# Sliding-window attention of a fused decoder layer: the second two tiles' scores placed behind the first two tiles' turns, and one session of value products

## The chip, the cores and the metric

The kernel runs on one core of one Trainium2 chip. The metric is the time of one execution on the device in microseconds; a lower time is better. The kernel before was run three times for its time, and once more with a profile.

## What is computed

The layer takes 2048 tokens of width 1024 in fp32. It adds a mixer, a cross attention over a memory of 256 rows, and an MLP with the square of a ReLU. The change touches the mixer, and in it the sliding attention:

```python
hn = rms_norm(h, norm1_g[l])
hq, hf, hi, hg, sq, sk, sv = jnp.split(hn @ w_in[l], split_points, axis=-1)
y_hg = hgrn2_group(hq, hf, hi, hg, ...)          # 4 heads of 128, a gated recurrence in chunks of 64
y_sw = swa_group(sq, sk, sv, positions, ...)     # 8 query heads of 64, 2 key heads
h = h + jnp.concatenate([y_hg, y_sw], axis=-1) @ w_out[l]

def swa_group(q, k, v, positions, q_norm_g, k_norm_g, sinks):
    ...
    s = jnp.einsum('bnqhgd,bnkhd->bnhgqk', qb, kw) * (SW_HEAD_DIM ** -0.5)   # 128 queries, 256 keys
    s = jnp.where(valid[None, :, None, None], s, -jnp.inf)                   # causal, window of 128
    m = jnp.maximum(jnp.max(s, axis=-1, keepdims=True), sink)
    p = jnp.exp(s - m)
    denom = jnp.sum(p, axis=-1, keepdims=True) + jnp.exp(sink - m)
    o = jnp.einsum('bnhgqk,bnkhd->bnqhgd', p / denom, vw)
```

## The kernel before

**Blocks and panels.** The mixer works through four blocks of 512 tokens. For each block the projection by `w_in` is cut into weight panels. A panel has three products, `make n part` (lines 1573 to 1583 on TensorE), each of 8 matmuls of 128x512: the activations and weights are split into a high and a low half, parts 0 and 1 of a panel come out as alternating `hi,whi` and `lo,whi` matmuls and part 2 as eight `hi,wlo` matmuls. `take n` copies the result of a panel out of PSUM on ScalarE (L1135 to L1167).

**One list of steps for every engine.** `mixer_steps` writes a list of steps, `MIX_STEPS`, in one order for all engines. Each engine walks it in order and issues its own instructions for each step, if it has any, waiting on semaphores (`a_sc`, `a_s`, `a_pn`, `a_tr`, `a_pt` and others). So an instruction that waits holds everything behind it on its engine. The last block walks `LAST_STEPS`, which is the same list without the steps that prepare a next block, and with five steps put in by hand (L249 to L253): three parts of a cross-attention product (`cross_make`), the copy of its weights (`cross_second`), and the closing of the last gated head (`hg_end`).

**An attention part.** `attend(t)` (L189 to L200) gives the steps of attention pair t, which holds two query heads. There are four pairs for a block, and each has four tiles (a tile is one of the two heads, for two query blocks of 128). The steps of a tile:

- `scores`. TensorE makes scores for two tiles at once, on the even one (L1709, 8 matmuls of 64x256); the odd one issues nothing. VectorE reads a tile from PSUM, adds the mask and takes the maximum (L1515, two instructions and two reads of the accumulator). ScalarE makes the exponentials (L1253, two, and L1257).
- `scale`. VectorE adds the sink's term, takes the reciprocal and scales (L1527 to L1532).
- `turn`. TensorE transposes the scaled tile into the one PSUM bank `TURN` (L1721, 4 matmuls). ScalarE copies it to `pT` (L1265). A turn waits for the tile's scaling and for the copy of the turn before.
- `pv`. TensorE multiplies by the values (L1735), 8 matmuls on each odd tile for the two tiles so far.
- `att_out`. ScalarE copies the pair's result (L1271).

**What the attention is woven into.** `weave` (L110) puts the groups of a second list behind numbered groups of a first one; the numbers stand in `PLACES`. Into the groups of `attend(t)` it weaves the end of the gated head before (`hg_tail`: `hg_total`, `hg_end`, places "tail"), then three panels (places "pair"), then the steps that make the next head's decays (`gates`: `spans_join` on VectorE at L1378 to L1400, `spans_end` on VectorE at L1409 to L1416 and on ScalarE at L1210 and L1211; places "gates"). `with_out_gate` puts `out_gate` (ScalarE's exponentials at L1217 to L1222) behind the last turn of pairs 0 to 2 and its end behind `att_out`. `hg_end` (L1457, L1460) applies the gated head's norm on VectorE. Behind a pair stands the next gated head, `hg`, whose first step `hg_transpose` is L1625 on TensorE, with its state products (L1639), its reading of the state (L1670) and two panels of its own.

Of the kernel before, what the change touches and what calls it, by code (L numbers as in the profile page):

```python
# [26 lines left out]
P = 128  # L27
# [7 lines left out]
QT = TB // P  # L35
HEADS = 4
# [41 lines left out]
ATT = [(t, q) for t in range(SW_PAIRS) for q in range(QT)]  # L78
# [75 lines left out]
def mixer_steps():  # L154


    def rotated(n):
        return [[("sw_norm", n)], [("sw_root", n)], [("sw_rotate", n)]]

    def hg(h, beside):  # L160


        norm, root, rotate = rotated(beside)
        gates = [[("gate_start", h + 1)], [("gate_forget", h + 1)]]
        out = [[("out_gate", h)], [("out_gate_end", h)]]
        yield [("hg_transpose", h)]
        yield [("hg_scores", h, 0)]
        yield [("hg_scores", h, 1)]
        yield [("hg_delta", h)]
        yield norm  # L170
        yield [("hg_state", h)]
        yield [("hg_scores", h, 2)]
        yield root
        yield [("hg_o", h, 0)]
        yield from [out[0]] if h == 0 else [gates[0]] if h + 1 < HEADS else []
        yield [("hg_scores", h, 3)]
        yield [("hg_o", h, 1)]
        yield rotate + [("sw_halves",)] * (h == 0)
        yield from [out[1]] if h == 0 else [gates[0]] if h + 1 == HEADS else []
        yield [("hg_o", h, 2)]  # L180
        yield gates[1] if h else gates[0]
        yield [("hg_o", h, 3)]
        yield [("hg_square", h)]
        yield from [gates[1]] if h == 0 else []

    def hg_tail(h):
        return [[("hg_total", h)], [("hg_end", h)]]

    def attend(t):  # L189
        yield []  # L190
        for n in range(QT + 3):
            if n < QT:
                yield [("scores", t * QT + n)]
            if 0 <= n - 1 < QT:
                yield [("scale", t * QT + n - 1)] + [("turn", t * QT + n - 2)] * (n > 1)
            if n == QT + 1:
                yield [("turn", t * QT + n - 2)]
            if n >= 3:
                yield [("pv", t * QT + n - 3)]
        yield [("att_out", t)]  # L200

    def with_out_gate(steps, h):
        steps = list(steps)
        last = steps.index([("turn", h * QT - 1)])
        return steps[:last + 1] + [[("out_gate", h)]] + steps[last + 1:] + [[("out_gate_end", h)]]

    def each(kind):
        return [[(kind, k)] for k in range(KT)]

    yield from weave(hg(0, 0), panels(("sw_v", 0), ("sw_q", 0), ("hg_f", 1)), PLACES["head 0"])  # L210
    yield from weave([[("sw_values",)]] + hg_tail(0) + [[("sw_keys",)]] + rotated(1),
                     panels(("hg_q", 1)), PLACES["keys"])
    for h in range(1, HEADS + 1):
        attention = weave(attend(h - 1), hg_tail(h - 1) if h > 1 else [], PLACES["tail"])
        attention = weave(attention, panels(("hg_v", h), ("hg_g", h), ("sw_q", h) if h < NEXT else ("sw_k", h)), PLACES["pair"])
        attention = weave(attention, gates(h)[2:], PLACES["gates"])
        if h < HEADS:
            attention = with_out_gate(attention, h)
        yield from weave(attention, [[("norm_root", 0)]] if h == 2 else [], PLACES["root"])
        if h + 1 < HEADS:  # L220
            head = weave(hg(h, h + 1), panels(("hg_f", h + 1), ("hg_q", h + 1)), PLACES["head"])
            if h == 1:
                yield from weave(head, each("norm_square"), PLACES["squares"])
            else:
                yield from weave(head, each("norm_apply"), PLACES["apply"])
        elif h < HEADS:
            yield from weave(hg(h, h + 1), each("norm_split") + list(panels(("hg_f", NEXT), ("hg_q", NEXT))), PLACES["head 3"])
# [19 lines left out]
_end = LAST_STEPS.index(("hg_total", HEADS - 1)) + 1  # L247
LAST_STEPS[_end:] = [s for s in LAST_STEPS[_end:] if s != ("hg_end", HEADS - 1)]
_first = (SW_PAIRS - 1) * QT  # L249
for _step, _front in ((("cross_make", 0), ("scale", _first)), (("hg_end", HEADS - 1), ("scores", _first + 3)),  # L250
                      (("cross_make", 1), ("scores", _first + 3)), (("cross_make", 2), ("pv", _first)), (("cross_second",), ("pv", _first))):
    LAST_STEPS.insert(LAST_STEPS.index(_front), _step)
BEFORE_NORM = sum(s in RMS for s in MIX_STEPS[:MIX_STEPS.index(("norm_root", 0))])  # L253

# [502 lines left out]
def mixer(nc, block, sems, sh, xT, w_mix, rope_d, y_d, w_cross, lows_d):  # L757
# [17 lines left out]
    with ExitStack() as ctx:  # L775
# [50 lines left out]
        pT = sb("pT", [P, QT, TB])  # L826
# [61 lines left out]
        h_y = signal("hg_normed", HEADS)  # L888
# [17 lines left out]
        a_pt = signal("probabilities_copied", NA)  # L906
# [636 lines left out]
        def _(pe):  # L1543
# [65 lines left out]
            def turn(blk, steps):  # L1609
                for step in steps:  # L1610
# [73 lines left out]
                    elif kind == "sw_norm":  # L1684
                        n = step[1]
                        pe.wait_ge(copied.sem, copied.at(blk, panel_at("sw_q", n - 1) if n else panel_at("sw_k", 0)))
                        if n == 0:
                            total(blk, step, c("ones64"), hsq[:, n % 2, :])
                        else:
                            tile_totals(blk, step, hsq[:, n % 2, :])  # L1690
                    elif kind == "scores":
                        a = step[1]
                        t, q = ATT[a]
                        if q % 2:
                            continue
                        if q == 0:

                            pe.wait_ge(h_pr.sem, h_pr.at(blk, (t + 1) * NCH // 2 - 1))
                            pe.wait_ge(s_qk.sem, s_qk.at(blk, 1 + t))
                            pe.wait_ge(st_ok.sem, st_ok.at(blk, (t + 1) * (NCH + 1) - 1))  # L1700
                            if t == 0:
                                pe.wait_ge(v_ok.sem, v_ok.at(blk, 0))
                                pe.wait_ge(k_in.sem, k_in.at(blk, 0))
                        else:
                            pe.wait_ge(a_s.sem, a_s.at(blk, a - 2))
                        for i in range(2):
                            for odd in range(2):
                                rows = slice(odd * SW_D, (odd + 1) * SW_D)
                                last = pe.matmul(SCORE[(a + odd) % 3][:, i * 2 * P:(i + 1) * 2 * P],  # L1709
                                                 qk[rows, t % 2, (q + i) * P:(q + i + 1) * P],  # L1710
                                                 ksw[rows, t // 2, (q + i) * P:(q + i + 2) * P], start=True, stop=True)
                                if i:
                                    last.then_inc(a_sc.sem, 1)
                    elif kind == "turn":
                        a = step[1]
                        pe.wait_ge(a_pn.sem, a_pn.at(blk, a))
                        if ATT[a][1]:
                            pe.wait_ge(a_pt.sem, a_pt.at(blk, a - 1))
                        for kt in range(2):
                            for i in range(2):  # L1720
                                last = pe.transpose(TURN[:, (2 * kt + i) * P:(2 * kt + i + 1) * P],  # L1721
                                                    s_sb[:, a % 3, i, kt * P:(kt + 1) * P], c("ident"))
                        last.then_inc(a_tr.sem, 1)
                    elif kind == "pv":
                        a = step[1]
                        t, q = ATT[a]
                        if q % 2 == 0:
                            continue
                        if q == 1:
                            pe.wait_ge(h_y.sem, h_y.at(blk, t))  # L1730
                        pe.wait_ge(a_pt.sem, a_pt.at(blk, a))
                        for tq in (q - 1, q):
                            for kt in range(2):
                                for odd in range(2):
                                    last = pe.matmul(OUT[odd * SW_D:(odd + 1) * SW_D, tq * P:(tq + 1) * P],  # L1735
                                                     vsw[:, tq + kt, t // 2 * SW_D:(t // 2 + 1) * SW_D],
                                                     pT[:, q - 1 + odd, (2 * kt + tq - q + 1) * P:(2 * kt + tq - q + 2) * P],
                                                     start=kt == 0, stop=kt == 1)
                                    if tq == q and kt:
                                        last.then_inc(a_o.sem, 1)  # L1740

            pe.wait_ge(s_xhi, KT)
# [1607 lines left out]
```

## Time and profile before

| | |
|---|---|
| time, median of three runs | 2658.15 us (2656.53 to 2660.71) |
| the profiled execution's own time | 2651.37 us |
| its span | 2649.6 us |
| mean granted clock of TensorE | 0.984 of full speed |
| TensorE (PE) busy | 2512.9 us |
| VectorE (DVE) busy | 1732.5 us |
| ScalarE (ACT) busy | 1138.2 us |
| mixer with its four blocks of attention | some 100 to 960 us of the span |

The span runs from the first to the last instruction of the profiled execution; the time has 1.8 us more around it. Busy shares are averages over the mixer, the cross attention and the MLP, so a stage has to be read for itself. Granted clock 1.00 is TensorE's 2.4 GHz level, 0.50 its 1.2 GHz level.

### The profile page before, as it was taken

What the parts mean: (1) busy time and instruction counts of PE and PEld (TensorE: products, weight loads), DVE (VectorE), ACT (ScalarE), POOL (GpSimd) and SP (SyncE); (2) the same over time, 40 slices, a digit from 0 to 9 for tenths busy, and PEclk for the clock granted to TensorE, in tenths of its full rate; (3) what the DMA queues carried; (4) which work ended last, traced back from release to release, by engine and by line L of the source; (5) the groups of instructions that cost most, each with busy time, mean ns of one, the idle gap of its engine ahead of it and who ended that gap; (6) DMA issues with size and microseconds to landing.
All of it is one profiled execution on the core that took longest, in us unless ns stands there. A gap on an engine that the chain in (4) does not pass through costs nothing.

```text
span 2649.6 us, 40212 instructions
## 1 busy us (share of the span) xinstructions
PE 2512.9 (95%) x14110; PEld 2028.1 (77%) x14110; DVE 1732.5 (65%) x3014; ACT 1138.2 (43%) x2164; POOL 892.6 (34%) x1018
## 2 busy tenths in 40 slices
PE   7898989899899899989998999999999999999999
PEld 5676767677667677868777888878888888888887
DVE  6678667657766747566656776787666354556665
ACT  5465455555555535644655322342223323323331
POOL 1333100000000055347424766747665222222222
PEclk9999999999999899999999999999999999999999
DMA  4432433343353343164224334323244953444664
GB/s 184 150 115 88 174 118 113 118 163 107 102 186 120 115 166 109 53 241 170 72 94 157 108 131 167 128 96 126 97 137 167 304 167 104 143 133 147 209 187 143
DMA packets 186562, 371.67 MB, mean 140 GB/s; under 512 B 13936, under 2 KB 79984, under 8 KB 183664
## 3 DMA queue, kind: packets, MB, share of 16 engines
q1 hardware_dynamic: 181200, 359.51, 40.6%
q10 hardware_dynamic: 5152, 9.51, 1.0%
q8 instruction: 114, 1.87, 0.3%
q14 instruction: 96, 0.79, 0.1%
HBM read 286.71 MB, written 79.89 MB: 138 GB/s over the span
## 4 chain that ended last, share of the span: by engine, by line
PE 75%; DVE 11%; ACT 6%; issue 5%; DMA 2%; POOL 1%; ACTq 0%; SPq 0%; DVEq 0%; POOLq 0%
PE bank L3264 8%; PE bank L3266 8%; PE bank L3268 8%; PE bank L3244 6%; PE bank L3241 6%; PE bank L3240 6%; PE bank L1573 5%; PE bank L1576 4%; PE bank L1583 4%; PE bank L2189 3%; PE bank L2190 3%; PE bank L2194 3%; PE bank L1656 2%; PE bank L2241 1%; PE bank L2220 1%
## 5 line engine op out<-in xcount | busy, mean ns | idle before, releaser
L478 POOL TENSOR_TENSOR wlo<-raw,whi 128x256 fp32r<-128x256 f32 x372 | 321.3, 895 | 1082.7 <-ACT whi L1180 610.5
L1573 PE MATMUL bank<-hi,whi 128*128 128x512 f32 x704 | 298.8, 424 | 2.7 <-ACT whi L1176 1.3
L1576 PE MATMUL bank<-lo,whi 128*128 128x512 f32 x704 | 283.7, 403 | 0.0
L3264 PE MATMUL bank<-hi,whi 128*128 128x512 f32 x896 | 275.9, 389 | 0.0
L3268 PE MATMUL bank<-hi,wlo 128*128 128x512 f32 x896 | 275.9, 389 | 0.0
L3266 PE MATMUL bank<-lo,whi 128*128 128x512 f32 x896 | 275.9, 389 | 0.0
L3056 DVE TENSOR_TENSOR lo<-h,hi 128x1024 fp32r<-128x1024 f32 x80 | 125.1, 1563 | 172.8 <-ACT hi L2820 172.8
L2751 POOL TENSOR_TENSOR wlo<-h,whi 128x256 fp32r<-128x256 f32 x160 | 126.3, 814 | 300.7 <-ACT whi L2812 300.7
L2189 PE MATMUL bank<-hi,whi 128*128 128x512 f32 x504 | 208.6, 414 | 11.1 <-DVE h L2082 6.4
L2190 PE MATMUL bank<-lo,whi 128*128 128x512 f32 x504 | 197.9, 393 | 0.0
L3264 PEld LDWEIGHTS bank<-hi,whi 128*128 128x128 f32 x896 | 168.2, 188 | 34.9
L3266 PEld LDWEIGHTS bank<-lo,whi 128*128 128x128 f32 x896 | 168.2, 188 | 34.9
L3268 PEld LDWEIGHTS bank<-hi,wlo 128*128 128x128 f32 x896 | 168.2, 188 | 34.9
L2733 POOL TENSOR_TENSOR wlo<-raw,whi 128x256 fp32r<-128x256 f32 x166 | 148.3, 919 | 122.5 <-ACT whi L2761 114.9
L1583 PE MATMUL bank<-hi,wlo 128*128 128x512 f32 x704 | 186.5, 407 | 0.0
L2812 ACT ACTIVATE whi<-h 128x512 fp32r<-128x512 f32 x80 | 50.6, 632 | 289.1 <-PE bank L3268 274.2
L1573 PEld LDWEIGHTS bank<-hi,whi 128*128 128x128 f32 x704 | 137.7, 196 | 42.2 <-issue 11.0
L2733 POOL TENSOR_TENSOR m_xlo<-raw,m_xhi 128x256 fp32r<-128x256 f32 x174 | 164.5, 978 | 0.0
L1576 PEld LDWEIGHTS bank<-lo,whi 128*128 128x128 f32 x704 | 138.1, 196 | 29.8 <-issue 3.2
L1583 PEld LDWEIGHTS bank<-hi,wlo 128*128 128x128 f32 x704 | 129.8, 190 | 36.5 <-issue 10.2
L2761 ACT ACTIVATE whi<-raw 128x512 fp32r<-128x512 f32 x87 | 54.5, 628 | 224.9 <-DMA raw<-w_mlp 181.9
L3240 PE MATMUL bank<-hi,whi 128*128 128x512 f32 x348 | 136.1, 391 | 1.7 <-issue 1.7
(387 smaller groups left out, 5600.3 us busy)
## 6 DMA issues: line engine op xcount, KB each, us to landing
h<-hidden_scratch SPq DMA_DIRECT2D x96, 512.0 KB, 4.1
raw<-w_mix SPq DMA_DIRECT2D x88, 512.0 KB, 4.0
raw<-w_cross SPq DMA_DIRECT2D x64, 512.0 KB, 3.5
raw<-w_mlp SPq DMA_DIRECT2D x64, 512.0 KB, 4.7
wlo<-mixer_lows_scratch SPq DMA_DIRECT2D x60, 512.0 KB, 3.7
hidden_scratch<-hT SPq DMA_DIRECT2D x116, 256.0 KB, 2.1
h<-w_mlp SPq DMA_DIRECT2D x112, 256.0 KB, 2.9
mixer_lows_scratch<-wlo SPq DMA_DIRECT2D x22, 512.0 KB, 2.9
```

Source lines behind the costliest of these rows:

```text
L478: last = pool.tensor_tensor(wlo[:, i, cols], raw[:, i, cols], whi[:, i, cols].bitcast(F32), ALU.subtract)
L1573: pe.matmul(out, w, hi[:, k, :], start=k == 0, stop=False)
L1576: pe.matmul(out, w, lo[:, k, :], start=False, stop=False)
L1583: last = pe.matmul(out, wlo[:, i % 2, k * P:(k + 1) * P], hi[:, k, :], start=False, stop=k == KT - 1)
L2189: pe.matmul(out, w, hi[b][:, k, :], start=k == 0, stop=False)
L2190: pe.matmul(out, w, lo[b][:, k, :], start=False, stop=False)
L2733: last = pool.tensor_tensor(lo_tile[:, cols], source(half, n, w)[:, cols], hi_tile[:, cols].bitcast(F32), ALU.subtract)
L3240: pe.matmul(acc, hi_tile[:, cols], parts(half, m, k)[0], start=k == 0, stop=False)
L3241: pe.matmul(acc, hi_tile[:, cols], parts(half, m, k)[1], start=False, stop=False)
L3264: pe.matmul(down_bank(i)[:], wh[:, cols], xh[:, i % 2, :], start=K == 0, stop=False)
L3266: pe.matmul(down_bank(i)[:], wh[:, cols], xl[:, i % 2, :], start=False, stop=False)
L3268: last = pe.matmul(down_bank(i)[:], wl[:, cols], xh[:, i % 2, :], start=False, stop=K == KD - 1)
```

## The change

`attend(t)` now writes its steps out: the scores of tiles 0 and 1, their scaling, their turns, then the scores of tiles 2 and 3, their scaling, their turns, then one `pv` step for the whole pair, then `att_out`. It yields 13 groups where it yielded 15, and `PLACES` is as it was, so the panels, `hg_tail` and the gates stand behind groups of the same numbers but of other content. On TensorE `pv` is one session of 16 matmuls, which waits for the head's norm (`h_y`) and for the last tile's copy. Of the hand-placed steps of the last block, `hg_end` stands ahead of the third tile's scores, `cross_make` 1 ahead of the second turn, `cross_make` 2 and `cross_second` ahead of the third turn. Lines of the changed file lie 3 higher up to `pv`, and 1 lower behind it.

```diff
@@ -187,16 +187,19 @@
         return [[("hg_total", h)], [("hg_end", h)]]
 
     def attend(t):
+        first = t * QT
         yield []
-        for n in range(QT + 3):
-            if n < QT:
-                yield [("scores", t * QT + n)]
-            if 0 <= n - 1 < QT:
-                yield [("scale", t * QT + n - 1)] + [("turn", t * QT + n - 2)] * (n > 1)
-            if n == QT + 1:
-                yield [("turn", t * QT + n - 2)]
-            if n >= 3:
-                yield [("pv", t * QT + n - 3)]
+        yield [("scores", first)]
+        yield [("scores", first + 1)]
+        yield [("scale", first)]
+        yield [("scale", first + 1), ("turn", first)]
+        yield [("turn", first + 1)]
+        yield [("scores", first + 2)]
+        yield [("scores", first + 3)]
+        yield [("scale", first + 2)]
+        yield [("scale", first + 3), ("turn", first + 2)]
+        yield [("turn", first + 3)]
+        yield [("pv", t)]
         yield [("att_out", t)]
 
     def with_out_gate(steps, h):
@@ -247,8 +250,8 @@
 _end = LAST_STEPS.index(("hg_total", HEADS - 1)) + 1
 LAST_STEPS[_end:] = [s for s in LAST_STEPS[_end:] if s != ("hg_end", HEADS - 1)]
 _first = (SW_PAIRS - 1) * QT
-for _step, _front in ((("cross_make", 0), ("scale", _first)), (("hg_end", HEADS - 1), ("scores", _first + 3)),
-                      (("cross_make", 1), ("scores", _first + 3)), (("cross_make", 2), ("pv", _first)), (("cross_second",), ("pv", _first))):
+for _step, _front in ((("cross_make", 0), ("scale", _first)), (("hg_end", HEADS - 1), ("scores", _first + 2)),
+                      (("cross_make", 1), ("turn", _first + 1)), (("cross_make", 2), ("turn", _first + 2)), (("cross_second",), ("turn", _first + 2))):
     LAST_STEPS.insert(LAST_STEPS.index(_front), _step)
 BEFORE_NORM = sum(s in RMS for s in MIX_STEPS[:MIX_STEPS.index(("norm_root", 0))])
 
@@ -1722,21 +1725,17 @@
                                                     s_sb[:, a % 3, i, kt * P:(kt + 1) * P], c("ident"))
                         last.then_inc(a_tr.sem, 1)
                     elif kind == "pv":
-                        a = step[1]
-                        t, q = ATT[a]
-                        if q % 2 == 0:
-                            continue
-                        if q == 1:
-                            pe.wait_ge(h_y.sem, h_y.at(blk, t))
-                        pe.wait_ge(a_pt.sem, a_pt.at(blk, a))
-                        for tq in (q - 1, q):
+                        t = step[1]
+                        pe.wait_ge(h_y.sem, h_y.at(blk, t))
+                        pe.wait_ge(a_pt.sem, a_pt.at(blk, (t + 1) * QT - 1))
+                        for tq in range(QT):
                             for kt in range(2):
                                 for odd in range(2):
                                     last = pe.matmul(OUT[odd * SW_D:(odd + 1) * SW_D, tq * P:(tq + 1) * P],
                                                      vsw[:, tq + kt, t // 2 * SW_D:(t // 2 + 1) * SW_D],
-                                                     pT[:, q - 1 + odd, (2 * kt + tq - q + 1) * P:(2 * kt + tq - q + 2) * P],
+                                                     pT[:, tq // 2 * 2 + odd, (2 * kt + tq % 2) * P:(2 * kt + tq % 2 + 1) * P],
                                                      start=kt == 0, stop=kt == 1)
-                                    if tq == q and kt:
+                                    if tq % 2 and kt:
                                         last.then_inc(a_o.sem, 1)
 
             pe.wait_ge(s_xhi, KT)
```

In TensorE's order for the end of pair 1 the second scores (L1709), the turns (L1721) and the value products (L1735) stood so before, between panel parts (L1573, L1576, L1583):

```order
L1709 MATMUL bank<-ksw,qk 128x256 x4
L1583 MATMUL bank<-hi,wlo 128x512 x8
...
L1721 MATMUL bank<-con,s_sb 128x128 x4
...
L1721 MATMUL bank<-con,s_sb 128x128 x4
L1583 MATMUL bank<-hi,wlo 128x512 x8
L1721 MATMUL bank<-con,s_sb 128x128 x4
L1735 MATMUL bank<-pT,vsw 64x128 x8
L1721 MATMUL bank<-con,s_sb 128x128 x4
L1735 MATMUL bank<-pT,vsw 64x128 x8
L1625 MATMUL bank<-con,vT 128x128 x4
```

and now (the lines are 3 higher):

```order
L1724 MATMUL bank<-con,s_sb 128x128 x4
L1586 MATMUL bank<-hi,wlo 128x512 x8
...
L1724 MATMUL bank<-con,s_sb 128x128 x4
L1712 MATMUL bank<-ksw,qk 128x256 x4
...
L1586 MATMUL bank<-hi,wlo 128x512 x8
L1724 MATMUL bank<-con,s_sb 128x128 x8
L1734 MATMUL bank<-pT,vsw 64x128 x16
L1628 MATMUL bank<-con,vT 128x128 x4
```

The second scores moved from ahead of the first turn to behind the second one; two panel parts are left between them and the third turn. Turns 3 and 4 of the pair follow each other, and all the value products follow them.

In VectorE's order behind `hg_end` (L1457 and L1460) the reading of scores (L1515), a join (L1392 to L1399) and the scaling (L1527 to L1532) stood so before:

```order
L1460 TENSOR_TENSOR h<-h,gate 128x512
L1515 ISA s_sb,stat<-bank,con,nsink,qr 128x256
...
L1392 TENSOR_TENSOR h<-h,span 128x16x2x8
...
L1527 TENSOR_TENSOR stat<-stat 128x2
...
L1532 TENSOR_SCALAR s_sb<-s_sb,stat 128x256 x2
L1515 ISA s_sb,stat<-bank,con,nsink,qr 128x256
...
L1392 TENSOR_TENSOR h<-h,span 128x8x2x16
```

and now:

```order
L1463 TENSOR_TENSOR h<-h,gate 128x512
L1530 TENSOR_TENSOR stat<-stat 128x2
...
L1535 TENSOR_SCALAR s_sb<-s_sb,stat 128x256 x2
...
L1395 TENSOR_TENSOR h<-h,span 128x16x2x8
...
L1518 ISA s_sb,stat<-bank,con,nsink,qr 128x256
...
L1395 TENSOR_TENSOR h<-h,span 128x8x2x16
...
L1518 ISA s_sb,stat<-bank,con,nsink,qr 128x256
```

Behind `hg_end` the scaling of tile 1 now comes first; the readings of tiles 2 and 3 stand one join later, with a join between them.

In ScalarE's order for the end of pair 1 the copies of turns (L1265), `spans_end` (L1210, L1211), `take` (L1166, L1167) and `out_gate` (L1217 to L1222) stood so before:

```order
L1265 ACTIVATE pT<-bank 128x512
...
L1210 ACTIVATE kend<-h 128x8x32
L1211 ACTIVATE qdec<-h 128x8x32
L1265 ACTIVATE pT<-bank 128x512
...
L1166 ACTIVATE tn<-bank,vec 128x512
L1167 ACTIVATE hsq<-bank 128x512
L1265 ACTIVATE pT<-bank 128x512
...
L1217 ACTIVATE eg<-gate 128x512
...
L1271 ACTIVATE h<-bank 128x512
```

and now:

```order
L1213 ACTIVATE kend<-h 128x8x32
L1214 ACTIVATE qdec<-h 128x8x32
L1268 ACTIVATE pT<-bank 128x512 x2
...
L1220 ACTIVATE eg<-gate 128x512
...
L1169 ACTIVATE tn<-bank,vec 128x512
L1170 ACTIVATE hsq<-bank 128x512
L1274 ACTIVATE h<-bank 128x512
```

The two copies of `spans_end` now stand ahead of the copies of both last turns, and `out_gate` ahead of the `take` (`tn`, `hsq`).

## Rows read from the trace of the kernel before

**Rows 1.** The page, busy time of each engine, its share and instructions.

```profile
PE 2512.9 (95%) x14110; PEld 2028.1 (77%) x14110; DVE 1732.5 (65%) x3014; ACT 1138.2 (43%) x2164; POOL 892.6 (34%) x1018
```

**Rows 2.** Waits of PE: who waited for what; us in total, times, longest.

```profile
PE bank L1735 <- ACT pT L1265: 11.0, 16, 0.7
...
PE bank L1721 <- ACT pT L1265: 8.6, 7, 2.2
```

**Rows 3.** Timeline of PE, pair 1, block 2: start, us, instruction, shapes, [idle before <-releaser].

```profile
626.30 0.40 PE L1573 MATMUL bank<-hi,whi 128*128 128x512 f32 x1
...
630.03 1.14 PE L1709 MATMUL bank<-ksw,qk 64*128 64x256 f32 x8
...
631.10 2.11 PE L1583 MATMUL bank<-hi,wlo 128*128 128x512 f32 x8
...
634.86 0.60 PE L1721 MATMUL bank<-con,s_sb 128*128 128x128 f32 x4
635.21 0.48 PE L1573 MATMUL bank<-hi,whi 128*128 128x512 f32 x1
...
641.00 0.66 PE L1721 MATMUL bank<-con,s_sb 128*128 128x128 f32 x4
642.34 1.09 PE L1735 MATMUL bank<-pT,vsw 128*64 128x128 f32 x16 [0.69 <-ACT pT L1265]
643.37 0.66 PE L1625 MATMUL bank<-con,vT 128*128 128x128 f32 x4
```

**Rows 4.** Timeline, block 2, pair 0: first scores on PE, first reading on DVE.

```profile
569.15 1.13 PE L1709 MATMUL bank<-ksw,qk 64*128 64x256 f32 x8 [1.52 <-issue]
...
570.44 0.54 DVE L1515 CUSTOM_DVE_ANT_0 s_sb<-bank,con,nsink 128x256 f32<-128x256 f32 x1 [0.38 <-issue]
```

**Rows 5.** Timeline of DVE, pair 1, block 2, from the fourth tile's reading on.

```profile
635.69 0.55 DVE L1515 CUSTOM_DVE_ANT_0 s_sb<-bank,con,nsink 128x256 f32<-128x256 f32 x1 [1.31 <-PE bank L1721]
...
636.62 0.42 DVE L1392 TENSOR_TENSOR h<-h,span 128x256 f32<-128x256 f32 x1
...
637.70 0.15 DVE L1527 TENSOR_TENSOR stat<-stat 128x2 f32<-128x2 f32 x1
...
638.62 0.42 DVE L1414 TENSOR_TENSOR kend<-h,span 128x256 f32<-128x256 f32 x1
...
639.29 0.15 DVE L1527 TENSOR_TENSOR stat<-stat 128x2 f32<-128x2 f32 x1
```

**Rows 6.** Timeline of ACT, pair 1, block 2, exponentials of the fourth tile to the last copy.

```profile
636.74 0.51 ACT L1253 ACTIVATE s_sb<-s_sb,stat 128x256 f32<-128x256 f32 x1 [0.57 <-DVE stat L1515]
...
637.93 0.57 ACT L1265 ACTIVATE pT<-bank 128x512 f32<-128x512 f32 x1
638.41 0.40 ACT L1210 ACTIVATE kend<-h 128x256 f32<-128x256 f32 x1
638.71 0.40 ACT L1211 ACTIVATE qdec<-h 128x256 f32<-128x256 f32 x1
...
640.58 0.68 ACT L1166 ACTIVATE tn<-bank,vec 128x512 f32<-128x512 f32 x1
...
641.69 0.60 ACT L1265 ACTIVATE pT<-bank 128x512 f32<-128x512 f32 x1
```

**Rows 7.** Pair 2, block 2: its window (us, busy of PE, PEld, DVE, ACT, POOL, clock), timeline rows.

```profile
671.76:690.60 18.84, 16.81 (x107) 12.91 (x105) 15.00 (x53) 14.04 (x36) 0.00 (x0) 1.00 0.49 163
...
679.98 0.54 DVE L1515 CUSTOM_DVE_ANT_0 s_sb<-bank,con,nsink 128x256 f32<-128x256 f32 x1
...
694.23 1.16 PE L1639 MATMUL bank<-vtok,ktok 64*128 64x128 f32 x16 [0.76 <-ACT ktok L1232]
```

**Rows 8.** Long waits of PE in the timeline, and the clock granted behind the first.

```profile
613.76 0.34 PE L1670 MATMUL bank<-qdec,st 128*64 128x64 f32 x4 [2.82 <-DVE hs L1450]
...
614.00:617.50 3.50, 3.50 (x23) 2.81 (x20) 3.40 (x6) 0.60 (x1) 0.00 (x0) 0.55 0.02 5
...
786.53 1.14 PE L1709 MATMUL bank<-ksw,qk 64*128 64x256 f32 x8 [2.53 <-issue]
```

## The prediction

> **What bounds the kernel now.** I read the page first, then the waits of TensorE (PE), then the timelines of PE, VectorE (DVE) and ScalarE (ACT) through one attention part, last the clock granted after long waits. The page has PE busy for 95% of the span [rows 1]: each microsecond in which PE stands idle, or works at half clock, is the kernel's. The reader is to see in the waits what attention costs PE today: 11.0 us in 16 waits of the value products for the copy `pT`, and 8.6 us in 7 waits of a turn for the copy of the turn before, the longest 2.2 [rows 2].
>
> An attention part, called pair t (t = 0 to 3), has four tiles, 0 to 3, and runs four times (blocks 0 to 3), woven into three weight panels whose parts (8 matmuls of 512 columns) keep PE busy while DVE and ACT make the softmax. In the timeline of pair 1 in block 2, two parts run from 626.30 to 630.03 (3.73 us), the second scores take 1.07, two more parts 3.76 (631.10 to 634.86), a turn 0.35, and the last products start 1.34 after the last turn begins, which holds a wait of 0.69; the pair ends at 643.37, 17.07 us after the two parts began [rows 3]. The second scores start 11 us before the last turn: PE asks early for what it needs late.
>
> **The change part by part.** No arithmetic is added or removed; DVE, ACT and the DMA queues issue the same work. What moves:
>
> *1. The second scores go behind the second turn, two panel parts later.* I call their new start on PE zero and follow tiles 2 and 3 in the order in which DVE and ACT now issue them.
> - DVE reads the scores 1.29 after PE starts them (569.15 to 570.44) [rows 4]. Reading a tile takes 0.93 (635.69 to 636.62), the join that stands between the two tiles 1.08 (to 637.70); so tile 3 is read at 1.3 + 0.93 + 1.08 + 0.93 = 4.24. Scaling tile 2 takes 0.92 (to 638.62): ready at 5.16. `spans_end` takes 0.67 (to 639.29) and scaling tile 3, as long as tile 2, comes after it: ready at 6.76 [rows 5].
> - ACT starts a tile's exponentials 0.12 after DVE has read it and needs 1.19 (636.74 to 637.93): 5.55 for tile 3. Its two copies of `spans_end` take 0.70 and stand ahead of the copy of the turned tile 2: 6.25. A copy holds the queue for 0.48: 6.75 [rows 5, 6].
> - PE has the scores (1.07) and the two parts that are left (3.76): 4.83. It waits for tile 2 until 5.2, turns it (0.35), waits until 6.8 for the copy and for tile 3, turns that, starts the products 1.34 later, at 8.15, and ends them 2.06 later (2 x 1.03, 642.34 to 643.37) [rows 3]: 10.2.
>
> In front of zero stand two parts, a turn, two parts, a turn: 3.73 + 0.35 + 3.76 + 0.35 = 8.2. Together 18.4 against 17.07: **+1.3 us** for a pair of this form. Bounds: if the chain were hidden, the pairs would lose a bare copy (0.69) and gain back today's waits of turns, about nothing; if each of the three hand-overs to PE came 0.3 later than I read, +2.2.
>
> *2. All products in one session.* Their work is the same. The first session used to cover ACT's copy of turn 2; now PE sees that copy bare, as it does today between turn 3 and the products. This is in the 18.4 (from 5.55 to 6.8).
>
> *3. Steps that change their place against ACT.* The exponentials of the output gate now come ahead of the panel's `take`, so the two `take` instructions (1.11 us, 640.58 to 641.69 [rows 6]) no longer stand in a gap between two turns but in line, ahead of `att_out` and the copies of the next head. After pairs 0, 1 and 3 panel parts of that head hide this; after pair 2 there are none, and PE waits 0.76 for `ktok` already [rows 7]. There it costs up to 1.1.
>
> By pair:
> - Pair 1, four blocks: +1.3 each, 5.2.
> - Pair 2: in the first three blocks DVE is late from applying the norm. It ends `hg_end` at 679.98, so tile 1 would be scaled by 680.9, and PE, ready at 671.76 + 3.73 + 0.35 + 3.76 = 679.6, waits 1.3 at the second turn: 18.4 + 1.3 = 19.7 against 18.84, +0.9 [rows 7]. The 1.1 of ACT is longer and decides. In block 3 no norm is applied and the pair is as pair 1. 3 x 1.1 + 1.3 = 4.6.
> - Pair 3, three blocks, as pair 1: 3.9.
> - Pair 0, four blocks: three parts, not two, stand behind the second scores, and one behind the last turn. So the bare copy only moves, from before the products to before the last turn. But the first turn, two parts earlier, comes upon a tile that is just being scaled. I take +0.4 each, 1.6; bounds nothing and a whole scaling, 0.92 [rows 5].
> - Pair 3 of the last block has no panels, only the three parts of `cross_make`. There PE has its longest wait of a turn today, 2.2 [rows 2], and will wait about as long for tiles 2 and 3, which stand behind `hg_end`. Nothing, bounds -1 and +1.
>
> Sum of the waits: 5.2 + 4.6 + 3.9 + 1.6 = **15.3 us**.
>
> *4. PE's clock.* After the wait of 2.82 that ends at 613.76, the clock granted from 614.0 to 617.5 is 0.55 of full speed, nearly all of it the 1.2 GHz level: 0.45 x 3.5 = 1.6 us lost. After the wait of 2.53 that ends at 786.53, the scores take 1.14, as they do at 630.03: still 2.4 GHz [rows 3, 8]. So waits of this size drop the clock sometimes. At the end of a pair PE will idle some 0.4, 1.2 and 0.7 us with two short turns between, 2.3 us in all. That lies beside the second row, nearer to no fall; bounds none and all of 11. I take 4 of 11: **6.4 us**. The Trainium skill, "TensorE: Matmul & The Clock Gate" (A second HAM failure mode: psum-queue depth-cycling), says that small idle times between groups of matmuls, come often enough, make the clock swing between its two levels; by that all 11 would fall, and the sum would be 32.9 and not 21.7. The row at 786.53 speaks against "all".
>
> **Sum.** 15.3 + 6.4 = 21.7 us. The profiled execution took 2651.37 (span 2649.6): 2673.1 on its footing. It lies 6.8 under the median of the runs, 2658.15, and a new median should stand as much above it: 2679.9, 0.8% slower.
>
> **Rivals.**
> - *The clock falls at every pair end.* For it: three waits in a row, and half speed after the 2.82. Against: the 2.53. 15.3 + 11 x 1.6 = 32.9: 2691.1. The rule of the skill named above leads here.
> - *The heads swallow half of the delay.* PE waits for DVE in head parts too (the 2.82); where DVE does not move with PE, a pair's delay comes off such a wait. Against: after each pair DVE hangs on ACT's gate and on PE's scores, and both are late. Half of 15.3, no fall of the clock: 7.7, 2665.8.
> - *The chain stays hidden (not slower).* The first two turns come earlier, so DVE and ACT have their scaling, copies and splits done sooner and reach tiles 2 and 3 without a queue. It decides at the last turn: if the copy of tile 2 and the scaled tile 3 are there 5.2 us after the second scores start, and not at 6.8, PE waits for the bare copies alone. Then today's 8.6 us go and 11 x 0.69 = 7.6 come: -1, 2657. Against: five DVE steps and two ACT steps stand in the chain, all priced from rows, and no queue is counted in it.
> - *The change does not do what it says.* PE already takes scores in twos and skips every other value step, so the list of steps overstates the edit; but the rows of order show the scores past the second turn and the products merged.
>
> **How the numbers follow.** The forecast, with 0 to 8 falls of the clock and the unknowns of pairs 0 and 3 (+11 to +28), has 0.58; the clock at every end, and beyond (+28 to +41), 0.13; half swallowed (+5.3 to +11) 0.14; hidden 0.15, most of it at no change. 0.2% (5.3 us) is about what a measurement of this kernel tells from no change. Faster by over that 0.04, within it 0.11, slower 0.85. The range leaves out a little on each side: from +5 (2663) to +39 (2697). It is wide because one form repeats 15 times: a chain misread by 0.5 us is 7 us in the sum.
>
> **What would show it.** Right: 11 waits of about 1.2 us for `pT` at the last turn of pairs 1 to 3, so that all waits of turns for that copy come to 13 to 20 us; a wait of 0.3 to 0.4 for DVE's scaling at the third turn, and over 1 at the second turn of pair 2 in blocks 0 to 2; value products waiting at 11 or 12 places, not 16; windows at half clock at a few pair ends; 18.4 us for pair 1 of block 2. Wrong: no wait at the last turn (hidden); these waits, but shorter ones in the heads (swallowed); or a time that moves while the pairs keep their length.

## The result, and the profile after

The changed kernel took 2682.43 us (median of four runs, 2680.9 to 2685.54) against 2658.0 us before: ratio 1.0095, 95% interval 1.0083 to 1.0108, so 24.4 us slower. Its profiled execution took 2685.54 us, 3.1 above its median, where that of before lay 6.6 below the 2658.0. The two traces are therefore 34.1 us apart in span (2683.7 against 2649.6), some 10 more than the medians.

The page splits these 34.1 us. The first line is busy time, with as many instructions as in [rows 1]:

```profile
span 2683.7 us, 40212 instructions
...
PE 2526.7 (94%) x14110; PEld 2039.8 (76%) x14110; DVE 1735.6 (65%) x3014; ACT 1140.3 (42%) x2164; POOL 895.0 (33%) x1018
```

PE does the same 14110 matmuls in 2526.7 instead of 2512.9 us: 13.8 us more, which is work at the lower clock (mean granted clock 0.979 against 0.984). The other 20.3 us are idle time of PE. The waits of PE say where it is (who waited for what: us in total, times, longest):

```profile
PE bank L1724 <- DVE s_sb L1535: 25.3, 32, 2.2
...
PE bank L1712 <- issue: 12.0, 5, 3.8
...
PE bank L1734 <- ACT pT L1268: 9.3, 12, 0.8
...
PE bank L1724 <- ACT pT L1268: 4.0, 5, 1.0
...
PE bank L1642 <- ACT ktok L1235: 2.8, 4, 0.9
```

The same waits in the kernel before, as far as [rows 2] do not have them:

```profile
PE bank L1709 <- issue: 8.7, 5, 2.7
...
PE bank L1639 <- ACT ktok L1232: 4.0, 5, 1.1
...
PE bank L1721 <- DVE s_sb L1532: 1.8, 2, 0.9
```

Turns that wait for DVE's scaled tiles were 1.8 us in 2 waits and are 25.3 in 32. Turns that wait for the copy `pT` fell from 8.6 to 4.0, the value products from 11.0 in 16 to 9.3 in 12 [rows 2]. The three together: +17.2. The first scores of a part wait 3.3 longer in all, without a releaser that the profile shows; in the kernels below that wait lies between 8.4 and 16.3 with no pattern. Of these 3.3 us, 2.0 stand ahead of the first pair of block 0, before any step that the change moves, and there the scores start only 0.46 later (at 126.16 instead of 125.70). The wait for `ktok` is 2.8, and was 4.0.

Pair 1 of block 2 is the pair on which the sum was built. Its timeline on PE, to be laid beside [rows 3]:

```profile
645.99 0.40 PE L1576 MATMUL bank<-hi,whi 128*128 128x512 f32 x1
...
654.28 1.13 PE L1712 MATMUL bank<-ksw,qk 64*128 64x256 f32 x8
...
659.60 0.66 PE L1724 MATMUL bank<-con,s_sb 128*128 128x128 f32 x4 [0.32 <-DVE s_sb L1535]
661.19 0.66 PE L1724 MATMUL bank<-con,s_sb 128*128 128x128 f32 x4 [0.93 <-DVE s_sb L1535]
662.62 1.97 PE L1734 MATMUL bank<-pT,vsw 128*64 128x128 f32 x32 [0.78 <-ACT pT L1268]
664.52 0.66 PE L1628 MATMUL bank<-con,vT 128*128 128x128 f32 x4
```

Counted from the second scores (654.28), the third turn starts at 5.3, the last at 6.9, the products at 8.3, and they end at 10.2; the working had 5.2, 6.8, 8.15 and 10.2. From the two parts in front (645.99) to the end it is 18.53 us, with 18.4 forecast and 17.07 before.

The same stretch on DVE and ACT shows what the two turns waited for:

```profile
655.59 0.54 DVE L1518 CUSTOM_DVE_ANT_0 s_sb<-bank,con,nsink 128x256 f32<-128x256 f32 x1 [2.59 <-issue]
...
659.46 0.42 DVE L1417 TENSOR_TENSOR kend<-h,span 128x256 f32<-128x256 f32 x1
...
660.13 0.15 DVE L1530 TENSOR_TENSOR stat<-stat 128x2 f32<-128x2 f32 x1
```

```profile
659.84 0.40 ACT L1213 ACTIVATE kend<-h 128x256 f32<-128x256 f32 x1
...
660.45 0.57 ACT L1268 ACTIVATE pT<-bank 128x512 f32<-128x512 f32 x1
```

DVE reads the third tile 1.31 after PE starts its scores, is idle for 2.59 before, and from there runs without a gap; its scaling of the last tile starts at 660.13 and takes 0.92, and ACT's copy of the third turn starts at 660.45. Both are there at about 661.05, as the prediction had them (6.76 and 6.75). The profile puts the last turn's 0.93 down to the scaling, where the prediction expected the copy's name and 1.2 us: it counted 0.35 for the turn before, from one start to the next, and the profile counts idle time from that turn's end, 0.66 behind its start.

### The profile page after: what moved, and what is told of

The parts are those of the page before. It is cut to its first block, busy times and chain, and to the rows that moved or that the text cites. A ratio compares the mean times of both kernels' runs of the same rounds, so it can differ in the third digit from the quotient of the medians.

```text
span 2683.7 us, 40212 instructions
## 1 busy us (share of the span) xinstructions
PE 2526.7 (94%) x14110; PEld 2039.8 (76%) x14110; DVE 1735.6 (65%) x3014; ACT 1140.3 (42%) x2164; POOL 895.0 (33%) x1018
## 4 chain that ended last, share of the span: by engine, by line
PE 68%; DVE 12%; issue 9%; ACT 5%; POOL 4%; DMA 1%; ACTq 0%; DVEq 0%; SPq 0%; POOLq 0%
PE bank L3263 8%; PE bank L3265 8%; PE bank L3267 8%; PE bank L1576 5%; PE bank L3243 4%; PE bank L1579 4%; PE bank L3239 4%; PE bank L3240 4%; PE bank L1586 4%; PE bank L2188 3%; PE bank L2189 3%; PE bank L2193 3%; POOL m_xlo L2732 2%; POOL wlo L2732 2%; PE bank L1659 2%
## 5 line engine op out<-in xcount | busy, mean ns | idle before, releaser
L1576 PE MATMUL bank<-hi,whi 128*128 128x512 f32 x704 | 299.3, 425 | 3.9 <-ACT vT L1155 2.4
L1576 PEld LDWEIGHTS bank<-hi,whi 128*128 128x128 f32 x704 | 138.4, 197 | 47.7 <-issue 13.7
```

What stands on the lines that cost most here:

```text
L1576: pe.matmul(out, w, hi[:, k, :], start=k == 0, stop=False)
```

## The experiments

All ratios are to the kernel before on the same chip. The times in the expectations stand on the 2658 us of the first runs; before took 2653.3 to 2656.3 us here, so they are read as shares of it.

| kernel | median us | before | ratio, 95% interval |
|---|---|---|---|
| old order, one session | 2669.18 | 2653.27 | 1.0051 (1.0038 to 1.0065) |
| new order, two sessions | 2664.63 | 2653.27 | 1.0034 (1.0021 to 1.0048) |
| second scores one part later | 2708.93 | 2653.27 | 1.0209 (1.019 to 1.0227) |
| second scores one part earlier | 2685.28 | 2655.36 | 1.0108 (1.0092 to 1.0123) |
| join ahead of the readings | 2675.87 | 2653.27 | 1.0079 (1.0065 to 1.0093) |
| two sessions, take ahead of the gate | 2665.09 | 2655.36 | 1.0037 (1.0025 to 1.0049) |
| the change, take ahead of the gate | 2686.41 | 2655.36 | 1.0119 (1.0104 to 1.0134) |
| two sessions, take between the copies | 2661.11 | 2656.27 | 1.0022 (1.0011 to 1.0034) |
| three mends together | 2661.83 | 2656.27 | 1.0020 (1.0007 to 1.0032) |
| before, with cover | 2661.09 | 2655.36 | 1.0014 (1.0004 to 1.0025) |
| before, gate later | 2671.58 | 2656.27 | 1.0058 (1.0041 to 1.0076) |
| before, cover and gate later | 2669.83 | 2656.27 | 1.0055 (1.0038 to 1.0072) |

### One half of the change at a time

Old order, with the products in one session (the place of the hand-placed steps is kept):

```diff
-                yield [("pv", t * QT + n - 3)]
+                yield [("pv", t)] if n == QT + 2 else []
```

> The old order of all steps, only the value products are one session behind the last turn. Session theory (what costs is that nothing stands between the two last turns and the products come late as a block): the products start as late as before, behind turn, take and copy, but 16 instead of 8 are left, so each of the 12 pairs 1 to 3 ends 1.03 us later: +10 to +13 of waits, with some falls of the clock 2668 to 2676 us, and waits of the last turn for pT of 0.3 to 0.9 in some 12 places. Lateness theory (what costs is only that the second scores come two panel parts later): 2657 to 2661, no more than 0.3 per pair.

Measured 1.0051. In pair 1 of block 2, on PE:

```profile
640.41 1.13 PE L1709 MATMUL bank<-ksw,qk 64*128 64x256 f32 x8
...
651.20 0.63 PE L1721 MATMUL bank<-con,s_sb 128*128 128x128 f32 x4 [0.78 <-ACT pT L1265]
652.75 1.97 PE L1731 MATMUL bank<-pT,vsw 128*64 128x128 f32 x32 [0.93 <-ACT pT L1265]
...
654.65 0.66 PE L1625 MATMUL bank<-con,vT 128*128 128x128 f32 x4
```

From the second scores to the end it is 14.24 us instead of 13.34 [rows 3]: the products are late by what they used to cover. No DVE wait is in these rows, so the single session costs by itself.

New order, with the first half of the products between the third and the last turn:

```diff
-        yield [("scale", first + 3), ("turn", first + 2)]
+        yield [("scale", first + 3), ("turn", first + 2), ("pv", first + 1)]
...
-        yield [("pv", t)]
+        yield [("pv", first + 3)]
```

> The changed order, but the first half of the value products stands between the third and the last turn again. Session theory: the 1.03 us of products cover the 0.93 of the last turn; there remain 0.3 at the third turn and 0.8 instead of 0.7 at the second half, +0.4 for each of 11 pairs: 4.5 us over before, with fewer falls of the clock 2660 to 2668, 15 to 20 us faster than the change. Lateness theory: scaling of the fourth tile stays late whatever is done between, the last turn still waits 0.5 or more: 2673 to 2682.

Measured 1.0034. The same pair:

```profile
644.57 1.13 PE L1712 MATMUL bank<-ksw,qk 64*128 64x256 f32 x8
...
649.89 0.66 PE L1724 MATMUL bank<-con,s_sb 128*128 128x128 f32 x4 [0.32 <-DVE s_sb L1535]
650.48 1.09 PE L1738 MATMUL bank<-pT,vsw 128*64 128x128 f32 x16
651.50 0.66 PE L1724 MATMUL bank<-con,s_sb 128*128 128x128 f32 x4
652.85 1.09 PE L1738 MATMUL bank<-pT,vsw 128*64 128x128 f32 x16 [0.69 <-ACT pT L1268]
653.87 0.66 PE L1628 MATMUL bank<-con,vT 128*128 128x128 f32 x4
```

The last turn waits for nothing: 1.03 us of products lie over its 0.93. From the scores to the end it is 9.30, against 10.24 in the change. The lateness theory's 2673 is out; what is left is the 0.32, waits in block 0 and waits for `ktok` (both below). The two halves give +0.51% and +0.34%, together 0.85%; the change gives 0.95%.

### The place of the second scores

One panel part later, and one earlier (a join's place keeps its meaning):

```diff
-    "pair": (0, 1, 3, 4, 4, 6, 6, 8, 10, 12),
+    "pair": (0, 1, 3, 4, 4, 6, 6, 6, 10, 12),
-    "gates": (0, 3, 6, 9, 12, 15, 18),
+    "gates": (0, 3, 6, 9, 12, 16, 18),
```

> The changed order with the second scores one panel part (1.88 us) later still, in pairs 1 to 3; the join that stands between the readings is kept there. Lateness theory: PE has 1.88 less to do until the third tile is scaled, so the third turn waits 2.2 instead of 0.3 in 11 pairs: +20 us, and more falls of the clock: 2698 to 2715 us. Session theory: the last turn is bound by the copy before it, whose place moves with the third turn: also +20; but if DVE and ACT have slack ahead of the readings (they idle 2.6 and 1.7 there), only what the chain of priced steps says. Rival, that the time comes from the clock alone: no new waits, 2680 to 2688.

```diff
-    "pair": (0, 1, 3, 4, 4, 6, 6, 8, 10, 12),
+    "pair": (0, 1, 3, 4, 4, 6, 8, 8, 10, 12),
```

> The changed order with the second scores one panel part (1.88 us) earlier in pairs 1 to 3. If lateness is a matter of the chain alone, the third turn's 0.32 goes and the last turn waits for the bare copy (0.8 instead of 0.93): -0.45 in 11 pairs, -5 us against the change, so 0.7% to 0.8% over before. If lateness as such costs (the second scores should be as early as they were), half of what the later scores cost comes back: -10 us or more, under 0.6% over before. If the clock makes the difference: no more than 0.1% from the change's 0.95%.

Later: 1.0209, some 30 us over the change. The end of pair 3, block 2, on PE:

```profile
783.46 0.66 PE L1724 MATMUL bank<-con,s_sb 128*128 128x128 f32 x4 [2.14 <-DVE s_sb L1535]
785.05 1.04 PE L1724 MATMUL bank<-con,s_sb 128*128 128x128 f32 x4 [0.93 <-DVE s_sb L1535]
786.86 3.68 PE L1734 MATMUL bank<-pT,vsw 128*64 128x128 f32 x32 [0.78 <-ACT pT L1268]
```

The third turn waits 2.14: the 0.32 and the part of 1.88 that is gone, as the chain has it. The products behind it take 3.68 instead of 1.97, that is half clock.

Earlier: 1.0108, no gain at all. The forecasts of a gain, by the chain and by lateness, both missed; the third, no more than 0.1% from the change, lies inside the interval. In pair 1 of blocks 1 and 2 it went as the chain says: the third turn waits for nothing and the last one 0.78 instead of 0.93. But the part was taken from between the first two turns, and there, in pair 2 of block 2, PE now stands:

```profile
704.62 1.03 PE L1724 MATMUL bank<-con,s_sb 128*128 128x128 f32 x4 [3.00 <-DVE s_sb L1535]
705.57 2.08 PE L1712 MATMUL bank<-ksw,qk 64*128 64x256 f32 x8
```

The second tile's scaling stands behind `hg_end` on DVE and is not ready. So the second scores sit between two chains, with a part too few on either side.

### The join in the chain

```diff
-    "gates": (0, 3, 6, 9, 12, 15, 18),
+    "gates": (0, 3, 6, 9, 12, 14, 18),
```

> The changed order with the fifth join ahead of the readings of tiles 3 and 4 in pairs 1 to 3, where DVE idles 2.6 us. By the chain of the prediction the fourth tile is read 1.08 earlier; then ACT's exponentials and the copy of the third turn bind: last turn at 6.1 instead of 6.9 after the second scores, no wait at the third turn: -0.8 in 11 pairs, 2672 to 2676 us. If the last turn waits for the bare copy of the third alone, whatever DVE does: third turn -0.3, last turn the same 0.9: 2677 to 2681. If the clock alone makes the difference: no change, 2680 to 2685.

Measured 1.0079, where the change has 1.0095; the two intervals overlap, so a gain is not shown. Taken as shares, the first forecast was 0.53% to 0.68% over before and the second 0.71% to 0.87%: the second. In pair 3 of block 2 the third turn waits for nothing, yet the last one still waits:

```profile
762.85 0.66 PE L1724 MATMUL bank<-con,s_sb 128*128 128x128 f32 x4 [0.94 <-DVE s_sb L1535]
```

The third turn can't come before PE's own two parts are done, DVE's `spans_end` (0.67) stands ahead of the last scaling, and the bare copy takes 0.8 anyhow. Where three things are ready together, taking one away gives little. In block 0 the join in its new place makes the third turn later: in pairs 0, 1 and 3 it waits 1.18, 1.18 and 1.36 there, and 0, 0.32 and 0.81 in the change.

### ScalarE's queue behind the pair

Three kernels move the `take`: ahead of the output gate in the two-session kernel and in the change, and between the two last copies, where it stood before, in the two-session kernel.

```diff
-        return steps[:last + 1] + [[("out_gate", h)]] + steps[last + 1:] + [[("out_gate_end", h)]]
+        return steps[:last + 2] + [[("out_gate", h)]] + steps[last + 2:] + [[("out_gate_end", h)]]
```

> Two sessions in the changed order, and ScalarE's take ahead of the output gate's exponentials in pairs 1 and 2. If the order of the two costs what the prediction said (1.1 us behind pair 2, at the products that wait for ktok), the 7.2 us of these waits in the two-session kernel fall to 4, 3 to 4 us less: 0.15% to 0.25% over before. If not: 0.34% as without it, ktok waits 6 to 7.

> The change itself, with only ScalarE's take ahead of the output gate's exponentials. If the one session of products, 1 us longer behind the last copy, covers the take already, nothing moves: 0.9% to 1.0% over before, ktok waits 2 to 3 us in all. If the order costs 1.1 behind pair 2 here too: 3 us less, 0.8%.

```diff
-    "pair": (0, 1, 3, 4, 4, 6, 6, 8, 10, 12),
+    "pair": (0, 1, 3, 4, 4, 6, 6, 8, 10, 11),
```

> Two sessions in the changed order, with ScalarE's take between the copies of the two last turns in pairs 1 to 3, where it stood before. If the take, once it stands behind the last copy, is what delays ktok in the head (whatever its order to the output gate), the 7.2 us of ktok waits fall to 4 or less: 3 us less, 0.15% to 0.25% over before. If PE simply reaches ktok earlier, because the products are split: 7, and 0.34% as without it.

The state products behind pair 2 of block 2, one row each from the change, from two sessions with the take ahead of the gate, and from two sessions with the take between the copies:

```profile
716.76 1.16 PE L1642 MATMUL bank<-vtok,ktok 64*128 64x128 f32 x16 [0.85 <-ACT ktok L1235]
```

```profile
708.84 1.16 PE L1642 MATMUL bank<-vtok,ktok 64*128 64x128 f32 x16 [1.83 <-ACT ktok L1235]
```

```profile
699.19 1.16 PE L1642 MATMUL bank<-vtok,ktok 64*128 64x128 f32 x16 [0.76 <-ACT ktok L1235]
```

A take behind the last copy costs PE 1.07 there (1.83 against 0.76 [rows 7]), whatever its order to the gate (1.81 with the gate first); put back between the copies it costs nothing: all waits for `ktok` come to 3.0 us instead of 7.2. The ratio is 1.0022 where it was 1.0034, with intervals that overlap. In the change the wait is 0.85 although the take stands behind: its one session keeps PE busy for 1.03 us more while ACT works the take off. The change with the take ahead of the gate is not faster (1.0119), and neither forecast fits it: its waits for `ktok` are 4.1 us in all. Its waits at the turns are no longer than the change's, PE is busy for 4.5 us more (2531.2), and why its clock was lower is not settled.

### The mends together, and cover for the kernel before

The three mends: two sessions, take between the copies, join ahead of the readings.

> The changed order with three mends: two sessions, take between the last copies, the fifth join ahead of the last readings. Adding up the single results (third turn -0.32 in 11 pairs, ktok -3): 0.05% to 0.2% over before; clock as before. If lateness has a price of its own at the second turns and the first scores, which no mend touches: still 0.25% to 0.35%.

Measured 1.0020, with an interval that reaches into both forecasts. Pair 3 of block 2, from the first to the last row that matters:

```profile
728.92 1.13 PE L1712 MATMUL bank<-ksw,qk 64*128 64x256 f32 x8
...
750.85 1.09 PE L1738 MATMUL bank<-pT,vsw 128*64 128x128 f32 x16 [0.69 <-ACT pT L1268]
751.87 0.65 PE L1628 MATMUL bank<-con,vT 128*128 128x128 f32 x4
```

It takes 22.95 us, against 23.20 before (720.31 to 743.51), with the 0.69 as its only wait. Block 0 is not mended: its four pairs are 8 us longer than before's in these two traces (106.9 against 98.8), with waits of 1.0 to 1.9 for DVE's scaling at the turns. One mend brings part of these waits, the join: the third turns of pairs 0, 1 and 3 wait 1.18, 1.17 and 1.37, and 0, 0.32 and 0.87 with the two sessions alone. Of the 8 us, 5.2 are lost at half clock, by the granted clock of this one trace. Over all its executions the kernel has the mean clock of the kernel before (0.983, of 12 and of 23), so a lower clock is not what is left of the 0.20%, and how much of that lies in block 0 is not settled.

Cover for the kernel before: a quarter of the products between the last turns, a quarter and the next head's `kend` turns behind the last turn, and take behind the last copy. The core of it:

```diff
-                        for tq in (q - 1, q):
+                        for tq in ((0,), (1,), (2, 3))[q - 1]:
...
-                yield [("pv", t * QT + n - 3)]
+                yield [("hg_keys", t + 1)] * (n == QT + 2 and t + 1 < HEADS) + [("pv", t * QT + n - 3)]
```

> The kernel before with other cover for the last copies: a quarter of the products between the two last turns, a quarter and (pairs 0 to 2) the turning of the next head's keys between the last turn and the second half, and take behind the last turn's copy on ScalarE. By the session theory the 0.69 at the second half goes in up to 12 to 15 places and the last turn comes 0.3 earlier: 6 to 9 us faster than before, 0.2% to 0.35%. If ScalarE's queue behind the pair binds (vtok, ktok come no earlier), the same time appears as waits for ktok in the head: within 0.1% of before.

Measured 1.0014: slower. The products' 11.0 us of waits [rows 2] are gone altogether from this kernel's list of waits, but these rows stand in it:

```profile
PE bank L1715 <- issue: 13.3, 5, 3.9
...
PE bank L1645 <- ACT ktok L1232: 7.3, 4, 1.8
...
PE bank L2196 <- ACT whi L1993: 6.6, 3, 4.2
```

In the kernel before the three are 8.7, 4.0 and 3.9. PE's idle time (span less busy) is 137.8, and was 136.7: all of the 11 us came back. The rest of the longer span is work at the lower clock: PE is busy for 2520.2 us, 7.3 more, and over its 12 executions the mean granted clock is 0.981, where the kernel before has 0.983 on the same chip. The 3.3 of `ktok` follow from the cover, since PE comes to it earlier and ACT, which has the take behind the last copy, does not; the other two also vary between kernels without it, so what gave back the rest is not settled. Moving the output gate into the head, behind its second scores, was meant to free ACT for `ktok`:

```diff
-        yield [("hg_scores", h, 1)]
-        yield [("hg_delta", h)]
+        yield [("hg_scores", h, 1)] + [("out_gate", h)] * (h > 0)
+        yield [("hg_delta", h)] + [("out_gate_end", h)] * (h > 0)
...
-        if h < HEADS:
-            attention = with_out_gate(attention, h)
```

> The kernel before with the output gate's steps of heads 1 to 3 moved from behind the last turn into the head, behind its second scores, so that ScalarE copies vtok and ktok 2.5 us earlier. The 4.0 us of ktok waits go. If nothing else waits for the gate: 3 to 6 us faster than before, 0.1% to 0.25%. If ScalarE and VectorE then come late to the head's own chain (the waits for hs, 13.9 us, grow): same or slower.

> The covered kernel with the output gate moved into the head as well. If ScalarE's queue behind the pair is what gave back the 11 us that the cover had won (ktok waits 7.3 instead of 4.0): ktok waits 0 to 2, 0.2% to 0.4% faster than before. If the heads are bound by another chain (hs, st, the first scores of a pair), the time comes back there: within 0.15% of before.

Both are slower, 1.0058 and 1.0055; for the second kernel neither forecast holds. In the first the wait for `ktok` fell to 1.8, and the one for the state took its place: this row stands in its waits where the kernel before has 17.9.

```profile
PE bank L1663 <- DVE st L1433: 33.9, 4, 8.5
```

In the second kernel that wait is 34.5, with 0.9 for `ktok`. No version tried beats the kernel before.

## Why the prediction held, and where its steps missed

**The chain of the second scores (step 1)** was right to within 0.2 us at each of its four points, and one part more or less of cover (work that PE has in hand while a chain runs) moved the third turn as the chain says. One of its signs did not come: turns were to wait 13 to 20 us for the copy `pT`, and wait 4.0 for it and 25.3 for DVE's scaling. **One session (step 2)** was folded into the same 18.4; the experiments give it its own weight: +0.51% alone, and splitting it takes most of the change's cost back. The wait at the last turn hangs on the single session: 0.78 with it in the old order, 0.93 in the change, and none with the new order and two sessions.

**Step 3 missed.** It put 1.1 us behind pair 2, at `ktok`, in three blocks. The mechanism is there (1.07 in the two-session kernel), but in the change the longer session of step 2 covers it: a step was priced without the other step's effect on PE. Pair 2 paid the chain's 1.3 instead. The second turn's lateness behind `hg_end`, put at 1.3, came in full in block 0 alone (1.89); in blocks 1 and 2 it came as two shorter waits, the panel part's for `vT` and the turn's. In block 2:

```profile
699.75 0.50 PE L1576 MATMUL bank<-hi,whi 128*128 128x512 f32 x1 [0.55 <-ACT vT L1155]
...
702.21 0.66 PE L1724 MATMUL bank<-con,s_sb 128*128 128x128 f32 x4 [0.32 <-DVE s_sb L1535]
```

From one pair's first scores to the next pair's, less the time lost at half clock (by the granted clock of each stretch), the two traces differ by 1.3 us over the four pairs 0, 4.5 over the pairs 1, 5.0 over the pairs 2 and 5.4 over the three pairs 3 (forecast 1.6, 5.2, 4.6, 3.9): 16.2 in all, against 15.3. That pair 2's size is nearly right is luck, as two errors cancel in it. Pair 3 is larger by 1.5, and 1.2 of this is the wait ahead of the next block's first scores, which has no releaser that the profile shows.

**The clock (step 4)** was forecast at 4 falls in 11 pair ends, 6.4 us. This term was too small. The trace has 4 in 11, and that the count is met is luck: two of the four are pairs 2 and 3 of block 0, whose three waits come to 2.6 and 2.5 us and not to the usual 2.0, while the rows of the working came from block 2. These four cost 8.5 us by the granted clock. There are falls in other places too, most of all in block 0, where turns wait up to 2.2 us for DVE; with all of them PE's busy time differs by 13.8 us in the two profiled executions. In the medians it is less. The four executions of the change have a granted clock of 0.979 or 0.980, and the 50 of the kernel before that were run beside the experiments 0.983 on average (0.979 to 0.986). By that some 10 of the 24.4 us are clock and some 15 are waits, where 6.4 and 15.3 were forecast; this is an estimate, from executions that were not run together. Of two pairs with the same three waits (0.3, 0.9, 0.8) one falls and the other doesn't, in windows of the changed kernel behind pair 3 of block 1 and behind pair 1 of block 2 (us, busy of PE, PEld, DVE, ACT, POOL, clock, DMA share, GB/s):

```profile
541.90:545.40 3.50, 3.50 (x31) 3.17 (x28) 0.00 (x0) 0.60 (x1) 0.00 (x0) 0.61 0.11 21
...
664.50:668.00 3.50, 3.50 (x38) 2.87 (x38) 3.01 (x5) 3.46 (x8) 0.00 (x0) 1.00 0.00 0
```

**The rivals.** "At every pair end" is out for the change: 7 of 11 ends kept 2.4 GHz (granted clock 1.00); with the second scores one part later all 11 fall. The Trainium skill, "TensorE: Matmul & The Clock Gate" (A second HAM failure mode: psum-queue depth-cycling), has frequent small idle times between groups of matmuls swing the clock; these two traces show that at 4 of 11 ends and at 11 of 11. "Hidden" is out by the 25.3 us of turns waiting for DVE. "The heads swallow half" is out too: pairs and heads together grew by 16.2 us, the full price of the waits. That the change does what it says is seen in the timeline of pair 1: scores behind the second turn, one session of 32 rows.

## What to carry to other kernels

A step that feeds a long chain on other engines belongs early, as long as the work that it passes does not cover another chain: one part earlier gained nothing here. Work that needs nothing from the chain belongs between its hand-overs: half a session of products was worth nearly a microsecond between two turns, and none in one block behind them. When two edits change the same queue, price the second with the first in place. And covering a wait pays only if the next thing PE needs is ready earlier too; before covering one, look up who is waited for next.

## What the runs showed of the hardware

The time lost at the lower clock grows faster than the idle time that brings it. Each of the 14 traces has 11 pair ends that lie alike (pairs 1 to 3 of blocks 0 to 2, pairs 1 and 2 of block 3). By the sum of the three waits there, ahead of the last two turns and of the products, and by falls of the granted clock to 0.50 there or just behind:

| sum of the waits, us | pair ends | falls |
|---|---|---|
| under 1.3 | 73 | 0 |
| 1.3 to 1.9 | 42 | 1 |
| 2.0 to 2.1 | 17 | 4 |
| 2.3 to 3.1 | 11 | 6 |
| 3.6 to 4.4 | 11 | 11 |

The 11 of the last line are all from the kernel with the second scores one part later. There PE is busy for 2539.6 us with the same matmuls, 26.7 more than before, beside 30.8 of added idle time; in the change it is 13.8 beside 20.3. The counts are of single traces, and which of two like ends falls is not settled.
